# Four output tiles behind each of five norms, begun ahead of the stage border

## What was changed

For each of five norms, the first two output tiles of the next stage are computed from tokens scaled by the gain alone (`Lead.act`, `Lead.dve`), at the end of the stage before. The root is multiplied onto the result in PSUM afterwards (`Lead.finish`, for the PEER queries `lead_set`); where a norm has a shift, two more columns of the moving operand carry the shift vector, and their product is added as a bias on the way out (`Lead.out`). The sums of squares stand behind three chunks of these products (four at mix1). Then two more output tiles are computed from the normalised tokens, in the same block, so the rounding of all chunks and three more weight splits move ahead of the border as well. Weights of the first 1024 outputs come in pieces of 4 chunks by 256 outputs in place of 2 by 512. In layer 1's attention the second two tiles need the latents alone, and the context tokens are normalised later, during the query tiles. Layer 0's attention computes keys first. Loads run up to five pieces further. The core of the diff:

```diff
+        norm_signals = [tuple(signal(f"{n}{i}") for n in ("root_done", "rstd_done", "scaled_done", "rounded_done", "parted_done"))
+                        for i in range(2)]
+        plain_rounded, plain_parted = signal("plain_rounded"), signal("plain_parted")
+        lead_rounded, lead_parted, lead_scaled = signal("lead_rounded"), signal("lead_parted"), signal("lead_scaled")
...
+                self.lead, self.space = lead, space
+                self.passes = passes or [tuple(range(segs))]
+                self.bank = 4 if lead else 0
...
+            def inverse(self, act):
+
+                act.activation(self.root[:, :], ps[:, self.bank, 0:self.n], ACT.Ln if self.logs else ACT.Sqrt,
+                               bias=eps[:, :], scale=1.0 / D).then_inc(self.root_done.h, 1)
+                if self.logs:
+                    act.wait_ge(self.root_done.h, self.root_done.at(1))
+                    act.activation(self.rstd[:, :], self.root[:, :], ACT.Exp, scale=-0.5).then_inc(self.rstd_done.h, 1)
+            def round(self, act, a, b, before=None, turn=0):
+
+                for c in range(a, b):
+                    if before:
+                        before(c)
+                    act.wait_ge(self.scaled.h, self.scaled.at(turn * C + c + 1))
+                    for s in self.passes[turn]:
+                        t = self.segment(s)
+                        kind, add = (ACT.Copy, {}) if self.shift is None else (ACT.Identity, {"bias": self.shift(c, s)})
+                        ins = act.activation(self.parts[0][:, c, t], self.x[:, c, t], kind, **add)
+                    ins.then_inc(self.rounded.h, 1)
...
+        class Lead:
+            def __init__(self, first, parts, second, shifts=None, sums_at=3, made=None):
+                self.first, self.parts, self.shifts, self.sums_at, self.made = first, parts, shifts, sums_at, made
+                self.second = second
+                self.more = 5
+            def places(self, norm, j):
+                return [ps[:, norm.segs * j + s, 0:T] for s in range(norm.segs)]
+            def act_shift(self, act):
+                if self.shifts is not None:
+                    if self.made:
+                        act.wait_ge(*self.made)
+                    for s in range(self.shifts.shape[2]):
+                        ins = act.activation(self.parts[0][:, :, s, T:T + 2], self.shifts[:, :, s:s + 1].broadcast_to([P, C, 2]), ACT.Copy)
+                    ins.then_inc(lead_rounded.h, 1)
+            def dve_shift(self, dve):
+                if self.shifts is not None:
+                    if self.made:
+                        dve.wait_ge(*self.made)
+                    dve.wait_ge(lead_rounded.h, lead_rounded.at(1))
+                    for s in range(self.shifts.shape[2]):
+                        ins = dve.tensor_tensor(self.parts[1][:, :, s, T:T + 2], self.shifts[:, :, s:s + 1].broadcast_to([P, C, 2]),
+                                                self.parts[0][:, :, s, T:T + 2].bitcast(F32), ALU.subtract)
+                    ins.then_inc(lead_parted.h, 1)
+            def upto(self, c):
+                return c + 1 + (self.shifts is not None)
+            def act(self, act, norm, a, b, by):
+                for c in range(a, b):
+                    act.wait_ge(by.h, by.at(c + 1))
+                    for s in range(norm.segs):
+                        ins = act.activation(self.parts[0][:, c, s, 0:T], norm.src[:, c, norm.segment(s)], ACT.Copy, scale=norm.gain(c, s))
+                    ins.then_inc(lead_rounded.h, 1)
+            def dve(self, dve, norm, a, b):
+                for c in range(a, b):
+                    dve.wait_ge(lead_rounded.h, lead_rounded.at(self.upto(c)))
+                    for s in range(norm.segs):
+                        ins = dve.scalar_tensor_tensor(out=self.parts[1][:, c, s, 0:T], in0=norm.src[:, c, norm.segment(s)], scalar=norm.gain(c, s),
+                                                       in1=self.parts[0][:, c, s, 0:T].bitcast(F32), op0=ALU.mult, op1=ALU.subtract)
+                    ins.then_inc(lead_parted.h, 1)
+            def pe(self, pe, norm, folds):
+                n = T if self.shifts is None else T + 2
+                for c in range(C):
+                    if c == self.sums_at:
+                        norm.sums(pe, [*range(folds + 1, C - 1), 0, C - 1], folds)
+                    at = pieces[self.first + c // 4][3]
+                    if c % 4 == 0:
+                        pe.wait_ge(lo_done, at + 1)
+                    pe.wait_ge(lead_parted.h, lead_parted.at(self.upto(c)))
+                    for j in range(2):
+                        w = c % 4 * 2 * P + j * P
+                        for s in range(norm.segs):
+                            mm = products(pe, ps[:, norm.segs * j + s, 0:n], [y[:, at % SPLIT, w:w + P] for y in (whi, wlo)],
+                                          [y[:, c, s, 0:n] for y in self.parts], c == 0, c == C - 1)
+                    if c % 4 == 3:
+                        mm.then_inc(piece_used, 1)
+                for c in range(C):
+                    at = pieces[self.first + 2 + c // 4][3]
+                    if c % 4 == 0:
+                        pe.wait_ge(lo_done, at + 1)
+                    pe.wait_ge(norm.parted.h, norm.parted.at(c + 1))
+                    for j in range(2):
+                        w = c % 4 * 2 * P + j * P
+                        place, columns, share = self.second(j)
+                        mm = products(pe, place, [y[:, at % SPLIT, w:w + P] for y in (whi, wlo)], [y[:, c, columns] for y in norm.parts],
+                                      c == 0 and not (share and j), c == C - 1, share)
+                    if c % 4 == 3:
+                        mm.then_inc(piece_used, 1)
+            def act_end(self, act, norm):
+                g = self.first
+                split_hi(act, g + 2)
+                if norm.n == T:
+                    split_hi(act, g + 3)
+                act.wait_ge(early_sums.h, early_sums.at(1))
+                norm.inverse(act)
+                if norm.n > T:
+                    split_hi(act, g + 3)
+                norm.round(act, 0, C, lambda c: split_hi(act, g + 4) if c == 5 else None)
+            def dve_end(self, dve, norm):
+                g = self.first
+                split_lo(dve, g + 2)
+                if norm.n == T:
+                    split_lo(dve, g + 3)
+                norm.invert(dve)
+                at = {5: g + 4} if norm.n == T else {2: g + 3, 5: g + 4}
+                norm.scale(dve, 0, C, lambda c: split_lo(dve, at[c]) if c in at else None)
+            def finish(self, dve, norm, j):
+                if self.shifts is not None:
+                    at = ps[:, norm.segs * j:norm.segs * j + norm.segs, T:T + 1]
+                    dve.tensor_copy(lead_bias[:, j, 0:norm.segs].unsqueeze(2), at).then_inc(lead_scaled.h, 1)
+                    place = ps[:, norm.segs * j:norm.segs * j + norm.segs, 0:T]
+                    dve.tensor_tensor(place, place, norm.rstd[:, :].rearrange("p (s t) -> p s t", t=T), ALU.mult).then_inc(lead_scaled.h, 1)
+            def out(self, act, norm, j, dst, kind):
+                act.wait_ge(lead_scaled.h, lead_scaled.at(2 * j + 2))
+                for s, place in enumerate(self.places(norm, j)):
+                    ins = act.activation(dst[:, s * T:s * T + T], place, kind, bias=lead_bias[:, j, s:s + 1])
+                return ins
+            def end(self):
+                n = C + (self.shifts is not None)
+                lead_rounded.advance(n)
+                lead_parted.advance(n)
...
+            after = list(range(then.lead.first, then.lead.first + then.lead.more)) if then else ahead(ids[-1] + 1)
+            lead = before.lead if before else None
+            DONE = 2 if lead else 0
...
-                        then.sums(pe, [*range(FOLDS + 1, C - 1), 0, C - 1], FOLDS)
+                        then.lead.pe(pe, then, FOLDS)
...
+                        if then.n == T:
+                            split_hi(act, after[1])
                         then.squares(act, c0 + len(jobs) - 1, c0 + len(jobs))
+                        then.lead.act(act, then, c0 + len(jobs) - 1, c0 + len(jobs), dve_evacuated)
+                        if then.n > T:
+                            split_hi(act, after[1])
+                        if has_act:
+                            then.load_table(act)
+                        then.lead.act_end(act, then)
+                    has_act = then and any(job[3] is not None for job in tiles[LAST][3])
                     if before:
...
+                    if lead:
+                        lead.finish(dve, before, 0)
+                        lead.finish(dve, before, 1)
...
+                    if then:
+                        then.lead.dve_shift(dve)
+                        then.lead.dve(dve, then, 0, spans[LAST - 1][1][-1][1])
...
+                        end = spans[LAST][1][-1][1]
+                        if then.n == T:
```

(160 more changed lines are left out.)

219 lines of the change are left out of this document (129 added, 90 removed).

## What the kernel has to compute

```python
def rms_norm(x, g):
    xf = x.astype(jnp.float32)
    y = xf * lax.rsqrt(jnp.mean(xf * xf, axis=-1, keepdims=True) + EPS)
    return (y * g.astype(jnp.float32)).astype(x.dtype)

def ada_norm(x, g, shift, scale):
    return rms_norm(x, g) * (1.0 + scale) + shift

def swiglu_ffn(h, w_in, w_out):
    a, g = jnp.split(h @ w_in, 2, axis=-1)
    return (jax.nn.silu(a) * g) @ w_out

# in second_block, layer i (0 and 1), latents of 256 tokens and context of 256 tokens:
        a_l = ada_norm(h, norm_mix[i], sh1_l, sc1_l)
        a_c = ada_norm(hc, norm_mix[i], sh1_c, sc1_c)
...
        h = h + g1_l * y_l
        h = h + g2_l * swiglu_ffn(ada_norm(h, norm_ffn[i], sh2_l, sc2_l), ffn_w_in[i], ffn_w_out[i])
```

## Baseline

| | before |
|---|---|
| median of 3 runs | 2168.83 us (2167.22 to 2169.51) |
| profiled execution, time / span | 2165.22 us / 2163.4 us |
| PE busy | 2059.6 us, 95% |
| DVE busy | 1252.7 us, 58% |
| ACT busy | 1037.4 us, 48% |
| weight split on DVE, mean of one | 1226 ns |
| mean granted TensorE clock | 0.979 of full |
| TensorE clock, 195 to 220 us | 0.93 |
| TensorE clock, 1145 to 1175 us | 0.83 |
| TensorE clock, 1798 to 1828 us | 0.89 |
| TensorE clock, 1955 to 1985 us | 0.94 |

### Profiler output for the unedited kernel

One profiled execution on the slowest core, in us unless ns is written; L12 is line 12 of the kernel. 1 busy time (PEld: TensorE's weight loads), 2 busy tenths in 40 slices (PEclk: granted clock), 3 DMA queues, 4 the chain that ended last, 5 costly groups with the idle time before them and its releaser, 6 DMA issues. The chain is left out here.

```text
span 2163.4 us, 36150 instructions
## 1 busy us (share of the span) xinstructions
PE 2059.6 (95%) x15028; PEld 1832.5 (85%) x15028; DVE 1252.7 (58%) x1939; ACT 1037.4 (48%) x1896; POOL 33.4 (2%) x32
## 2 busy tenths in 40 slices
PE   7978999999999999999997999989999998999998
PEld 6858999999999899999996876678888887679998
DVE  6676588878888555555565237553333225656554
ACT  5674444467776444444464227443232215555443
POOL 0000000000000000000010000010000001000000
PEclk9998999999999999999998999999999999999999
DMA  6603577754443777777754220122323332114653
GB/s 208 204 1 117 176 263 263 263 177 145 147 143 121 248 261 253 258 265 253 257 178 166 98 68 1 50 78 88 106 89 101 96 96 93 49 50 158 191 188 118
DMA packets 91250, 329.15 MB, mean 152 GB/s; under 512 B 10064, under 2 KB 12496, under 8 KB 90832
## 3 DMA queue, kind: packets, MB, share of 16 engines
q1 hardware_dynamic: 91088, 326.85, 45.8%
HBM read 325.76 MB, written 1.05 MB: 151 GB/s over the span
## 5 line engine op out<-in xcount | busy, mean ns | idle before, releaser
L321 DVE TENSOR_TENSOR wlo<-raw,whi 128x1024 fp32r<-128x1024 f32 (+1 forms) x502 | 614.5, 1226 | 556.7 <-ACT whi L315 553.9
L315 ACT ACTIVATE whi<-raw 128x1024 fp32r<-128x1024 f32 (+1 forms) x502 | 527.1, 1052 | 463.5 <-PE ps L503 419.3
L501 PE MATMUL ps<-x_hi,whi 128*128 128x512 f32 (+1 forms) x1040 | 357.7, 344 | 28.3 <-DVE x_lo L484 23.2
L502 PE MATMUL ps<-x_lo,whi 128*128 128x512 f32 (+1 forms) x1040 | 355.9, 342 | 0.0
L503 PE MATMUL ps<-x_hi,wlo 128*128 128x512 f32 (+1 forms) x1040 | 355.6, 342 | 0.0
L501 PE MATMUL ps<-xT_hi,whi 128*128 128x256 f32 x1152 | 329.5, 286 | 4.1 <-DVE xT_lo L482 4.1
L502 PE MATMUL ps<-xT_lo,whi 128*128 128x256 f32 x1152 | 322.2, 280 | 0.0
L503 PE MATMUL ps<-xT_hi,wlo 128*128 128x256 f32 x1152 | 322.0, 280 | 0.0
L501 PE MATMUL ps<-gh,whi 128*128 128x256 f32 x1024 | 289.8, 283 | 5.6 <-DVE gl L1813 5.6
L502 PE MATMUL ps<-gl,whi 128*128 128x256 f32 x1024 | 286.5, 280 | 0.0
L503 PE MATMUL ps<-gh,wlo 128*128 128x256 f32 x1024 | 286.3, 280 | 0.0
(11 more groups left out here) (354 smaller groups left out, 2967.4 us busy)
## 6 DMA issues: line engine op xcount, KB each, us to landing
raw<-peer_u_t SPq DMA_DIRECT2D x128, 512.0 KB, 3.6
raw<-peer_v_t SPq DMA_DIRECT2D x128, 512.0 KB, 4.4
raw<-ada_t SPq DMA_DIRECT2D x96, 512.0 KB, 5.4
raw<-ffn_in_t SPq DMA_DIRECT2D x88, 512.0 KB, 3.6
raw<-ffn_out_t SPq DMA_DIRECT2D x44, 512.0 KB, 3.5
raw<-qkv_t SPq DMA_DIRECT2D x36, 512.0 KB, 3.6
raw<-w_in_t SPq DMA_DIRECT2D x24, 512.0 KB, 4.2
raw<-peer_wq_t SPq DMA_DIRECT2D x16, 512.0 KB, 3.6
```

Source lines behind the costliest of these rows:

```text
L315: act.activation(whi[:, n % SPLIT, 0:w], raw[:, g % RAW, 0:w], ACT.Copy).then_inc(hi_done, 1)
L321: dve.tensor_tensor(wlo[:, n % SPLIT, 0:w], raw[:, g % RAW, 0:w], whi[:, n % SPLIT, 0:w].bitcast(F32), ALU.subtract).then_inc(lo_done, 1)
L501: pe.matmul(place, wh, xh, start=start, stop=False, skip_group_check=shared)
L502: pe.matmul(place, wh, xl, start=False, stop=False, skip_group_check=shared)
```

## On the chip

About level: a run takes 0.33% less time than it did.

The changed kernel takes 2161.03 us (median of 7 runs, 2158.26 to 2163.82) against 2168.83 us (7 runs): a ratio of 0.9967, 95% interval 0.9956 to 0.9979. That is faster by 7.8 us, and the forecast was 2146 us, 2133 at best and 2159 at worst: the direction was right, the size three times too large.

What follows compares the result with a forecast made beforehand. TensorE was taken to bound the kernel, idling at five borders. Gains of 3 x 6.5 + 2 x 2.5 = 24.5 us, less 2 us for added work, gave 2146 us, between 2133 and 2159 in 8 of 10 cases.

Steps and rivals of the forecast that it cites:

- TensorE's idle behind the norms goes away: At the five borders TensorE idles 27.3 us; products moved ahead, 11 us (narrow ones half), are more than the idle.
- A wide border gains 6.5 us: From a wide border's last column, four tiles take 33.6 us before and 27 us after, so 6.5 us gained.
- The same 6.5 us were booked for mix1: The sum counts three wide borders, mix1 among them, at 6.5 us gained each.
- mostly in engines with room: Over the kernel, copies, shift columns and finishing multiplications lie mostly in engines with room and cost 2 us.
- A narrow border gains 2.5 us: Each narrow border, with a 1.75 us reciprocal and a weight split placed ahead of the root, gains some 2.5 us.
- the clock's loss: Behind each border's idle, products at the lower clock lose another 2.8 us or so, about 12 us over five.
- The way to a slower kernel: At the borders VectorE delays sums, feeds second tiles slowly, clock stays low: 6 us a border more, 2175 us; slower 0.05.

## Afterwards

### Why the prediction was right in direction and wrong in size

The forecast was 2146 us; the kernel takes 2161.0 us against 2168.8 us. Five borders change: three wide ones with 512 tokens, into the first and second attention (mix0, mix1) and the first feed-forward (ffn0), and two narrow ones with 256, into the PEER queries and the second feed-forward (ffn1). At each, a first pair of output tiles is computed ahead of the norm's root and a second pair from the normalised tokens behind it.

**The main cause.** The gain of two wide borders is eaten at the third. With the second attention's border (mix1) put back as before, and the rest of the change kept, the kernel took 2154.1 us, 0.9935 of the kernel before (0.9922 to 0.9948) and 6.9 us faster than the whole change. The change takes away the idle of 5.85 us behind that norm, but it normalises the context tokens (half of the 512) later, in between the query projections. There each weight piece costs ScalarE and VectorE a split and two context chunks, in turns, 4.6 us (split to split, 1826.92 to 1831.53), while TensorE multiplies a piece in 2.85 us (24 products of 0.117 and a start at 1829.28, the last at 1832.13). The keys' root comes out of this queue late. TensorE's next sums go into the PSUM banks that its logarithm still has to read, so TensorE stands for 5.96 us, and the granted clock is 0.77 from 1830 to 1845 us; a wait of 1.47 us for a split ahead of it and idles of 0.62 and 0.83 us behind it come on top (for the last the profile shows no releaser). Other banks for these sums were not tried. With latents and context normalised in one pass the 5.96 us vanished and the time was 2154.5 us. With the root taken earlier in the same queue, the time was 2165.7 us: the wait went over to the weight splits. The Trainium skill, "PSUM — Partial Sum Buffer", section "Engine vs sequencer instructions", calls the queues of ScalarE and VectorE "strict FIFO"; the trace agrees, the logarithm at 1837.53 follows the two context chunks at 1834.26 and 1835.71 although its sums were made at 1822.86 to 1824.74.

**TensorE's idle behind the norms goes away.** Right: its waits for normalised chunks fell from 27.3 to 9.9 us.

**A wide border gains 6.5 us.** Nearly right for two of three. mix0 gained 7.5 us from its last column on, but the stage ahead of it took 1.7 us longer; ffn0 gained 4.9 us. At mix0 part of the size was luck: TensorE idled there for 7.1 us for the first chunk and 2.2 us for squares, where the forecast had 5.9 us from mix1. As forecast the second pair is paced by VectorE: at mix0 it works almost without a break from 1159.93 to 1175.5 us, and TensorE waits for chunks (2.3 us in three waits) while it has only 1.4 us of products for each.

**The same 6.5 us were booked for mix1, and 2 us in all for the rest of the new work, "mostly in engines with room".** This is the step that failed. The stretch from mix1's last column to the first scores grew from 70.5 to 76.7 us where 6.5 us less was forecast, a miss of 12.7 us on one border, where the whole forecast missed by 15 us. The sum priced mix1 as a wide border like the others and put nothing down for the context tokens' later normalising. Busy shares of 58% (VectorE) and 48% (ScalarE) over the span had been read as room; in this stretch both engines wait for each other, and their work on chunks and weight splits is what TensorE waits for. Even without that late rounding mix1 gained nothing: with one pass the stretch is 72.2 us. There the next work reads only the 256 latent columns, which gives TensorE 0.7 us a chunk (6 products of 0.117) to put under VectorE's 1.7 us.

**A narrow border gains 2.5 us.** Wrong as well, a further miss of 5 to 6 us in all: the PEER queries gained 0.6 us, ffn1 lost 0.9 to 1.9 us over the profiles. Before, ffn1's first four tiles stood 19.3 us behind the last column (1958.39 to 1977.65); less 2.5 us that would be 16.8; it took 19.5 us (1954.97 to 1974.48). The root starts 6.4 us behind the last column (1961.40) where it started 2.2 us behind it, since VectorE's last additions now alternate with the lead's subtractions and two weight splits stand ahead of the reciprocal; TensorE then idles for 2.93 us. Splitting the fourth weight piece behind the root, at both narrow borders, moved the reciprocal but not the end of VectorE's work (17.6 and 17.4 us behind the last column, some 16 us of each busy); that kernel took 2160.1 us against 2161.0 us. VectorE's sum of work is the limit there, as far as this one change of order shows.

**The forecast took the clock's loss to go with the idle.** Half right. At mix1's border it does: the granted clock was 1.00 from 1802 to 1817 us. At ffn1 an idle of 2.93 us, where it was 4.34 us before, is followed by 5.9 us at the lower level, 1.2 GHz, where a product takes 0.214 us in place of 0.117 us; in three other profiles of the same code it was 3.2 to 3.5 us, and 3.5 us before. The idle fell by a third and the clock's loss stayed. The Trainium skill, "TensorE: Matmul & The Clock Gate", section "HAM oscillation — how this bites in real kernels", tells of idle gaps between bursts that throw the clock back each time; the trace agrees in kind, with 5.9 us at a granted clock of 0.50 behind 2.93 us of idle.

**The way to a slower kernel** (2175 us) was that VectorE would feed the second pair so slowly that the clock stays low through it. At the wide borders it did not come: the granted clock was 1.00 from 1160 to 1176 us at mix0 and from 1437 to 1457 us at ffn0. At ffn1 the changed kernel's own profile comes near it, 5.9 us of the second pair's 8.3 us.

### What to carry to other kernels

Work that is moved out of one wait must be priced where it lands, in the order of its engine's queue: an engine at 50% over the span can be the one that the next stage waits for. Computing ahead paid where TensorE had 1.4 us of products under VectorE's 1.7 us for each chunk (two wide borders, 4.9 and 7.5 us), and not where it had 0.7 us under 1.7 us (the latents alone, with one pass at mix1). The ratio alone does not decide: at the narrow borders it is 0.7 us under 0.8 us, and there VectorE, with the reciprocal of 1.74 us and the weight splits, was busy for some 16 of the 17.6 us to its last low part. Undoing a change at one place at a time finds the place that gives the gain back: one border of five held 6.9 us here.

### What the runs showed of the hardware

Here the clock went with how idle time was cut, not only with how much there was. At ffn1 one idle of 2.93 us was followed by 5.9 us at a granted clock of 0.50 (3.2 to 3.5 us in three other profiles); with the weight split behind the root the idles for low parts came to 3.5 us in three pieces, the longest 1.6 us, and the granted clock was 1.00 over the second pair and its idles (10.9 us). The other narrow border shows the same: one idle of 2.86 us and a granted clock of 0.73 from 212 to 216 us, against 2.9 us in three pieces, the longest 1.1 us, and 1.00 from 206 to 216 us.

A table load of ScalarE took 1.28 us, and the function behind it started at once (load at 1836.24, logarithm at 1837.53). The Trainium skill, "ScalarE: Activation LUTs", section "What ACT_TABLE_LOAD costs", gives 1.28 us for the load and 1.38 us for a drain. The trace agrees with the first and shows no drain beside it: the rounding ahead of the load ended at 1836.22 (1835.71 + 0.51). The measurement decides.
